# First-layer head: where the root is applied, when weights and two pieces of side work are issued

**Profiler page.** The page is one execution under the profiler, slowest core; times in us unless marked ns, Lnnn a source line. Parts: engine busy times, 40 slices in busy tenths (PEclk is TensorE's granted clock), DMA queues, the critical chain, the costliest instruction groups (busy, mean ns, idle before and its releaser), DMA issues.

```text
span 2876.2 us, 45726 instructions; the slowest of 8 cores (2866.5 to 2876.2 us)
## 1 busy us (share of the span) xinstructions
PE 2808.3 (98%) x16060; PEld 1560.2 (54%) x16060; DVE 1397.1 (49%) x2503; ACT 812.3 (28%) x1325; POOL 312.1 (11%) x564
## 2 busy tenths in 40 slices
PE   7799999999999999999999999999999999999998
PEld 2355555544466655555565555464445665555545
DVE  3632245666677733223542323466667775232345
ACT  4301113533533320110331010245335333101024
POOL 1001000311221100100010000012112111000000
PEclk9899999999999999999999999999999999999999
DMA  9033120564354421321052220244543353222122
GB/s 195 10 51 59 30 37 1 84 100 68 58 93 71 85 37 23 55 35 30 1 89 37 37 37 16 37 67 74 81 82 60 67 85 57 37 37 37 16 59 89
DMA packets 91853, 160.13 MB, mean 56 GB/s; under 512 B 13040, under 2 KB 19952, under 8 KB 91632
## 3 DMA queue, kind: packets, MB, share of 16 engines
q0 software_dynamic: 74880, 136.35, 29.7%
q1 hardware_dynamic: 16608, 20.81, 2.4%
q10 hardware_dynamic: 144, 0.06, 0.0%
HBM read 284.76 MB, written 8.86 MB: 102 GB/s over the span
## 4 chain that ended last, share of the span: by engine, by line
PE 90%; DVE 3%; ACT 3%; issue 2%; DMA 2%; POOL 0%; DVEq 0%; ACTq 0%; SPq 0%; POOLq 0%
PE pb L215 90%; DMA h<-x 1%; DVE n L206 1%; DMA ring<-ffn_w_gate 1%; DVE vb L198 1%; ACT sq L194 1%; ACT L195 0%; ACT vb L870 0%; DVE h L206 0%; DVE cv L206 0%; DVE sq L198 0%; ACT stmp L194 0%; DVE stmp L198 0%; ACT rs L195 0%; ACT L870 0%
## 5 line engine op out<-in xcount | busy, mean ns | idle before, releaser
L215 PE MATMUL pb<-n,ring 128*128 128x384 bf16 (+2 forms) x11008 | 1935.2, 337 | 40.4 <-ACT n L194 13.8
L215 PEld LDWEIGHTS pb<-n,ring 128*128 128x128 bf16 x11008 | 1066.4, 98 | 880.7 <-issue 65.9
L215 PE MATMUL pb<-act,ring 128*128 128x512 bf16 (+2 forms) x3520 | 620.6, 338 | 3.7 <-DVE act L198 3.7
L198 DVE TENSOR_TENSOR act<-pb,stmp 128x384 bf16<-128x384 f32 (+2 forms) x424 | 245.4, 583 | 754.8 <-PE pb L215 661.6
L194 ACT ACTIVATE stmp<-pb 128x384 f32<-128x384 f32 (+2 forms) x424 | 213.4, 510 | 1201.6 <-PE pb L215 1173.3
L215 PEld LDWEIGHTS pb<-act,ring 128*128 128x128 bf16 x3520 | 343.8, 98 | 276.2 <-issue 6.6
L206 DVE SCALAR_TENSOR_TENSOR h<-pb,h 128x512 f32<-128x512 f32 (+2 forms) x560 | 317.8, 585 | 322.3 <-PE pb L215 322.0
L194 ACT ACTIVATE sq<-h 128x1024 f32<-128x1024 f32 (+3 forms) x140 | 119.8, 863 | 251.9 <-DVE h L206 236.5
L212 POOL DMA_DIRECT2D ring<-ffn_w_gate x88 | 47.3, 537 | 1107.8 <-PE pb L215 1087.6
L212 POOL DMA_DIRECT2D ring<-w_in x192 | 101.7, 538 | 395.8 <-PE pb L215 371.2
L206 DVE SCALAR_TENSOR_TENSOR cv<-xg,cv,cv 128x512 f32<-128x512 f32 (+3 forms) x160 | 103.4, 646 | 81.2 <-ACT cv L194 56.0
(11 more groups left out here) (84 smaller groups left out, 1085.8 us busy)
## 6 DMA issues: line engine op xcount, KB each, us to landing
ring<-w_in POOLq DMA_DIRECT2D x192, 256.0 KB, 5.7
ring<-ffn_w_gate POOLq DMA_DIRECT2D x88, 256.0 KB, 4.7
ring<-ffn_w_up POOLq DMA_DIRECT2D x88, 256.0 KB, 5.6
ring<-ffn_w_down POOLq DMA_DIRECT2D x88, 256.0 KB, 4.8
ring<-w_v POOLq DMA_DIRECT2D x32, 256.0 KB, 5.6
ring<-w_out POOLq DMA_DIRECT2D x32, 256.0 KB, 4.7
h<-x SPq DMA_DIRECT2D x8, 512.0 KB, 11.4
y<-h SPq DMA_DIRECT2D x8, 512.0 KB, 2.9
```

The lines of the kernel that those rows point to most:

```text
L198: return lambda e: e.tensor_tensor(out=out, in0=in0, in1=in1, op=op)
L215: return lambda e: e.matmul(out, lhsT=lhsT, rhs=rhs, start=start, stop=stop)
```

**Old kernel.**

| what | value |
| --- | --- |
| time, median of 3 runs (lowest) | 2877.07 us (2876.31) |
| the profiled execution's own time / span of its slowest core | 2877.21 us / 2876.2 us |
| TensorE (PE) busy | 2808.3 us, 98% |
| VectorE (DVE) / ScalarE (ACT) busy | 1397.1 us, 49% / 812.3 us, 28% |
| chain that ended last, share on PE | 90% |
| first matmul of tile 2 starts at | 106.16 us |

**Task.**

```python
def rms_norm(x, g):
    y = x * lax.rsqrt(jnp.mean(x * x, axis=-1, keepdims=True) + EPS)
    return y * g
def swiglu(x, w_gate, w_up, w_down):
    return (jax.nn.silu(x @ w_gate) * (x @ w_up)) @ w_down
...
def hybrid_layer(x, ...):                      # two layers
    h = x + 0.5 * swiglu(rms_norm(x, ffn1_norm), ffn1_w_gate, ffn1_w_up, ffn1_w_down)
    z = rms_norm(h, mix_norm) @ w_in + b_in
    u, v, gate_b, gate_c, x_in, g_a, g_b = jnp.split(z, SPLITS, axis=-1)
    u = gelu(u)
    v = layer_norm(gelu(v), v_ln_gain, v_ln_bias)   # samples' v is an output as well
    ...                                             # chunk mixing, short conv, gates, output projection
    h = h + m @ w_out
    h = h + 0.5 * swiglu(rms_norm(h, ffn2_norm), ffn2_w_gate, ffn2_w_up, ffn2_w_down)
    return h, new_buf, v
```

**Modification.** Four edits. In the first third of the first layer's first MLP, the second multiplication by the root moves from each `act` block of tiles 0 and 1 to each of their down sums (an extra VectorE operation per down sum, one less per block). At the start, the weights behind the first two wait for the second load of `x` and not the third, the last two ring slots are filled after the constants, and tile 0's scaled copies go from ScalarE to VectorE. In the last third of every MLP but the final one, no piece of `chain` is emitted between the gate and up products of the last tile, but for the first block. The statistics and the output of the samples' `v` come one stage later.

```diff
-        def work(pe_ns, dve_ns, ahead=1600.0, hold=False):
+        def work(pe_ns, dve_ns, ahead=1600.0, hold=0):
             sst["credit"] = min(sst["credit"] + pe_ns - dve_ns, ahead)
             sst["t"] += pe_ns
-            while not hold and sst["credit"] > 0:
-                if chain and sst["t"] - sst["last"] >= chain[0][1]:
+            while hold != 2 and sst["credit"] > 0:
+                if chain and hold == 0 and sst["t"] - sst["last"] >= chain[0][1]:
                     sst["credit"] -= pop_chain()
...
-            P.wait_tokens("pool", [first[2]])
-            wq.limit = None
+            P.wait_tokens("pool", [first[1]])
+            wq.limit = 16
             wq.pump()
             constants()
...
             for c in range(8):
-                scaled(0, c)
+                P.emit("dve", i_ts(n[:, c, 0:sz], h[:, c, 0:sz], cv[:, 0, 80 + c:81 + c], None, ALU.mult),
+                       reads=[hR[c][0], cvR[0]], writes=[nR[0][c]])
                 P.emit("act", i_act(buf[:, c, :], h[:, c, 0:sz], AF.Square), reads=[hR[c][0]], writes=[bR[c]])
-                if 1 <= c <= 6:
-                    P.emit("dve", i_tt(buf[:, 0, :], buf[:, 0, :], buf[:, c, :], ALU.add), reads=[bR[0], bR[c]], writes=[bR[0]])
+                if c >= 2:
+                    P.emit("dve", i_tt(buf[:, 0, :], buf[:, 0, :], buf[:, c - 1, :], ALU.add), reads=[bR[0], bR[c - 1]], writes=[bR[0]])
...
                     P.emit("act", i_act(st[:, 0:sz], st[:, 0:sz], AF.Silu), reads=[sR], writes=[sR])
-                    P.emit("dve", i_tt(st[:, 0:sz], bb[:, 0:sz], st[:, 0:sz], ALU.mult), reads=[bRb, sR], writes=[sR])
-                    P.emit("dve", i_tt(act[:, j, t0:t0 + sz], st[:, 0:sz], r, ALU.mult), reads=[sR, rR], writes=[actR[j][ti]])
+                    P.emit("dve", i_tt(act[:, j, t0:t0 + sz], bb[:, 0:sz], st[:, 0:sz], ALU.mult), reads=[bRb, sR], writes=[actR[j][ti]])
...
+                    if ti == 1:
+                        wq.limit = None
...
-                        work(pe_ns(sz, 16), tt_ns(sz, 3))
+                        work(pe_ns(sz, 16), tt_ns(sz, 2))
...
-                        work(pe_ns(sz), tt_ns(sz, 1.5))
+                        work(pe_ns(sz), tt_ns(sz))
...
-                    hold = gi == len(GROUPS) - 1 and j == j1 - 1
+                    hold = 0
+                    if gi == len(GROUPS) - 1:
+                        hold = 2 if j == j1 - 1 else (1 if ti == NT - 1 and not norm.final and j > j0 else 0)
...
+                        if late:
+                            st = stmp[ui % 2]
+                            sR = stR[ui % 2]
+                            ui += 1
+                            P.emit("dve", i_stt(st[:, 0:sz], b[:, 0:sz], 0.5, E["rs"][ti][:, 0:sz], ALU.mult, ALU.mult),
+                                   reads=[bR, E["rsR"][ti]], writes=[sR])
+                            P.emit("dve", i_tt(h[:, c, t0:t0 + sz], h[:, c, t0:t0 + sz], st[:, 0:sz], ALU.add),
+                                   reads=[sR, hR[c][ti]], writes=[hR[c][ti]])
+                            work(pe_ns(sz, nj), stt_ns(sz, 2))
+                            continue
                         work(pe_ns(sz, nj), stt_ns(sz))
...
-                    if half == 1 and ix == 5:
+                    if half == 1 and ix == 6:
                         sample_stats()
-                    if half == 1 and ix == 6:
+                    if half == 1 and ix == 7:
                         sample_out()
```

**Effect.** New time over old: 0.9981, so close to no change.

The changed kernel takes 2871.71 us (median of 18 runs), the kernel before 2877.07 us (18 runs): a ratio of 0.9981, 95% interval 0.9973 to 0.9989, so it is 5.4 us faster (3 to 8 us), where 14 had been forecast.

A forecast was written before the change was run, and what follows sets the result against it. It took TensorE to bound the whole span, leaving only its idle time, mostly in the head, limited by transfers, then VectorE's chain. 5.5 + 1 + 3 + 4 + 1.5 = 15, less one: 14 us, so 2863 us, range 2854 to 2872.

The forecast's parts named there:

- the head: Stretch up to tile 2's start: 5.5 us from VectorE's chain, 1 us from the clock, 3 us from starting weights sooner.
- the samples' statistics one stage later: Second half's v stage: saves nearly all of PE's 4.5 us wait for vs, in two pieces; counted as 4 us.
- the hold of the norm chain: Last narrow pairs: saves most of 3.7 us of waits for act, less the chain's cost elsewhere; 1 to 2 us.
- less one: Whole kernel: 1 us taken off the sum of 15 for waits that only move, leaving 14 us.
- one VectorE operation less in each of tile 1's eight blocks: Head, tile 1: a 0.69 us operation removed per block, all on VectorE's in-order chain; 5.5 us saved.
- the earlier weights: Kernel's start: weights begin some 4 us before 16.31 us but delay x's last two loads; 3 us saved.
- The clock term: Around tile 2's start: a shorter idle stretch spares part of the low clock, 0.72 before and 0.83 after; about 1 us.
- The rival of the prediction: Tile 3's norm ahead of tile 2's copies, plus bunched held chain, outweigh gains: about 2884 us; no separate chance given.
- the larger credit: Rival's first part, before tile 2: more credit per block lets tile 3's norm, with table loads, precede tile 2's copies.
- the held chain would bunch: Rival's second part: held norm work bunches at the next stage's start; with the first part, about 2884 us.

**Why the prediction was off: the head as sized, the two other edits turned into new waits.**

Forecast were 14 us, 9.5 from the head, 4 from the samples' statistics one stage later and 1.5 from the hold of the norm chain, less one. The head brought 11 us by itself, the samples nothing, and the hold took 7 us back: undoing it alone took the changed kernel from 2870.8 to 2863.8 us. That is the main cause of the shortfall. (11 less 7 is not 5.4 because the kernel before stood at 2876.5 us beside the result and at 2874.7 us beside the run with the head alone.)

**The head: right.** The forecast counted 5.5 us for one VectorE operation less in each of tile 1's eight blocks, 1 us for the clock and 3 us for the earlier weights, 9.5 us in all. The changed kernel starts the first matmul of tile 2 8.7 us sooner on the median core and still leads by 9.2 us at the end of the first MLP; the head's edits alone took the time from 2874.7 to 2863.6 us, 11.1 us. Moving the root alone won 6 us between tile 1's root and tile 2. The earlier weights (the first of those behind the first two issued at 12.47 us and not 16.31) together with tile 0's copies on VectorE won some 2 to 3.5 us at tile 1's root; which of the two did it was not tried, so the forecast's 3 us for the weights is borne out only as a sum. On the slowest core PE's one long wait before tile 2 stayed 13.1 us: PE arrived sooner by as much as VectorE finished sooner. The clock term of 1 us did not come: the granted clock was 0.70 in the idle stretch and 0.85 behind it, against 0.72 and 0.83. The Trainium skill ("TensorE: Matmul & The Clock Gate", "Part 1: The HAM clock gate") says that the array's clock follows how busy it has recently been; the trace agrees, with a granted clock of 0.70 in a stretch in which PE worked 1.55 of 14.6 us. The long idle piece was moved, not shortened. The one before it, for tile 2's norm sums, did shrink, from 5.78 to 2.72 us, and on this core the 32 matmuls behind it then took 7.07 and not 9.22 us, at granted clock 1.00. But that only lengthened the wait behind them: from those sums to tile 2 the changed kernel's cores took 20.8 to 21.4 us, with the clock low there (PE busy 9.5 us, then 11.5 us of wait) or full (7.8 and 13.1). VectorE's chain set the time, and its 23.8 us of before became 21.

**The samples' statistics one stage later: wrong, 0 us and not 4.** The step that failed was to take the removal of PE's two waits for `vs` (4.5 us) as time saved. With and without this edit, the head's edits took 2863.8 and 2863.6 us. PE ran through, reached the second half's mixer 4 us sooner and stood there for `u` (PE's timeline of the changed kernel: start, us, operation, idle before):

```profile
790.76 8.97 PE L215 MATMUL pb<-n,ring 128*128 128x384 bf16 x40 [4.98 <-ACT u L195]
```

ScalarE makes `u` after the last `vln` of the v stage (the part in which `v` of eight 128-token tiles is made with `w_v`, once for each half of the tokens; the mixer proper follows). In the kernel before, the first `u` began 44.9 us after the stage's first matmul, in the changed kernel 45.6 us. PE's eight tiles of the stage take some 3.5 us each, while ScalarE's and VectorE's relay has tiles 3.8 to 6.6 us apart towards its end (the starts of VectorE's first step on each: 765.6, 771.3, 777.9 and 781.7 us): PE stood early or it stood late. Taking tile 1's root (two table loads) out of this stage brought `u` only 1.7 us nearer and left a wait of 4.3 us, so ScalarE's load is a small part; that the handing back and forth paces the rest is read from the timeline, where each of the two engines waits for the other in turn, and was not tested by shortening it.

**The hold of the norm chain: wrong in sign, and the main cause of the shortfall.** The change keeps the norm's squares, sums and root of tiles 3 and 4 from being emitted among the last tile's gate and up products. The forecast took 1 to 2 us saved, from the waits for `act`, "less what the chain costs where it then goes". The step that failed is the second half of that term: of 3.7 us of waits 1 to 2 were to be left, so the price was put at some 2 us, without a row of the stage into which the work would go. Measured, the waits for `act` shrank by 1.4 us, and the edit as a whole lost 7 us. Undoing the hold took the changed kernel from 2870.8 to 2863.8 us; with the hold kept only where no mixer follows it took 2864.0 us, against 2870.3 us for the changed kernel beside it.

One stage shows where the time goes. From the first matmul of the first half's v stage to that of the second half's, every kernel without the hold there takes 225.7 to 225.9 us, on every core and in both layers (one core of the kernel before took 227.5 in layer 1). The changed kernel takes 226.7 to 228.6 us in layer 1 and 227.0 to 229.8 in layer 2; on its slowest core 2.5 and 3.0 us are lost so, 5.5 of the 7. Three things were to be read ahead of it:

First, the wait for `act` and the stall behind it were hidden under transfers. The mixer's first matmuls need all eight `w_v`, which start only when the last tile's blocks release their slots. Layer 2, kernel before; the first two rows are the first and the last `w_v` issued, the third the stage's start (start, us, engine, operation, idle before):

```profile
1911.45 0.53 POOL L212 DMA_DIRECT2D ring<-w_v  x1 [108.54 <-PE pb L215]
...
1918.79 0.53 POOL L212 DMA_DIRECT2D ring<-w_v  x1 [0.40 <-issue]
...
1929.50 20.88 PE L215 MATMUL pb<-ring,n 128*128 128x512 bf16 x96 [0.77 <-DVE h L206]
```

and the times from issue to landing of the eight `w_v`, least, median and most:

```profile
DMA to landing us min/median/max: 4.7/7.8/10.4
```

The last was issued at 1918.79 and took 10.4 us, so it landed at 1929.2; PE began at 1929.50. The profile put PE's 0.77 us down to `h`, but w_v set the start. This holds for the slower half of the cores (0, 2, 5 and 7), whose `w_v` landed 17.7 to 18.8 us after the first was issued; on the four others, one of each pair 0 and 1, 2 and 3, 4 and 5, 6 and 7, they landed after 13.6 to 14.5 us and lay there for 2.5 us or more. The changed kernel, same rows and same core:

```profile
1901.73 0.53 POOL L212 DMA_DIRECT2D ring<-w_v  x1 [108.62 <-PE pb L215]
...
1908.21 0.53 POOL L212 DMA_DIRECT2D ring<-w_v  x1 [0.40 <-issue]
...
1921.16 26.02 PE L215 MATMUL pb<-ring,n 128*128 128x512 bf16 x112 [3.58 <-DMA ring<-w_v]
```

```profile
DMA to landing us min/median/max: 5.0/8.5/12.6
```

The last landed at 1920.8. PE had finished its down sums 11.1 us sooner than before (1917.6 against 1928.7) and started the v stage 8.3 us sooner. The last `w_v` was issued 0.9 us closer to the first, and yet landed 19.1 us after it, not 17.7. (In layer 1 it was 19.0 us against 19.2, so next to nothing was won there either.) Keeping `w_in`'s transfers away from them, with the hold left in, took the wait for `w_v` from 7.1 to 3.0 us and the time to 2864.5 us; no run did this without the hold, so part of these 6 us may be won there too. The Trainium skill says ("DMA: Bandwidth & Descriptors", "Issuing engines are not separate DMA queues") that transfers end up on the same 16 DMA engines and interleave, whichever engine issues them; the trace agrees, with times to landing that grow from 5.0 to 12.6 us over these eight and a busy share of 0.92 at 134 GB/s from the first issue to the last landing.

Second, the held work comes back in a stage that has no room for it. Squares, sums, the root and the copies of tiles 3 and 4 then run in the first half's v stage, another relay, and PE meets a wait for `u` that the kernel before didn't have there:

```profile
1954.07 10.48 PE L215 MATMUL pb<-n,ring 128*128 128x512 bf16 x40 [2.04 <-ACT u L195]
```

This is core 4, layer 2. All eight cores show 0.9 us in layer 1. Applied to the kernel before by itself, the hold brought such waits of 0.9 to 2.1 us on every core in both layers.

Third, PE's idle time can cost clock. First the slowest core, core 5, behind its wait of 3.58 us for `w_v`; then core 4 behind its wait of 2.04 us for `u`, and core 1 of the same execution behind one of 2.03 us (window, length, then busy us and count of PE, weight loads, VectorE, ScalarE and GpSimd, PE's granted clock, DMA share, GB/s):

```profile
1922.00:1925.00 3.00, 3.00 (x8) 1.06 (x7) 0.69 (x1) 0.00 (x0) 0.00 (x0) 0.50 1.10 161
...
1954.00:1964.00 10.00, 9.93 (x39) 4.23 (x40) 7.77 (x14) 3.54 (x6) 4.24 (x9) 0.83 1.12 209
...
1954.00:1964.00 10.00, 10.00 (x51) 4.70 (x50) 8.25 (x14) 3.13 (x6) 3.59 (x7) 1.00 1.12 208
```

Core 5 ran at half clock (1.2 GHz) for a while. Core 4 took 10.48 us for the forty matmuls of 128x512 behind its wait, core 1 only 8.79 us at full clock:

```profile
1952.90 8.79 PE L215 MATMUL pb<-n,ring 128*128 128x512 bf16 x40 [2.03 <-ACT u L195]
```

So the same wait of 2 us brought half clock on one core and not on the other, and such a loss is some 1.7 us. From one v stage's start to the next core 4 took 229.8 us and not 225.9: 3.9 us lost, of which the wait is 2.0 and the slower matmuls 1.7. No kernel without the hold showed a lowered clock between these two points of layer 2, on any core. With `w_in` held back and the hold left in, seven of the eight cores lose only 1.1 to 1.5 us there, little more than the wait for `u` itself.

Only behind the first layer's second MLP, where gate and up products follow whose weights are in the ring, was there a gain: 1.2 to 1.3 us on every core. It is too small to be seen in the time.

**The rival of the prediction.** It feared that the larger credit would put tile 3's norm ahead of tile 2's copies, and that the held chain would bunch behind the stage: 2884 us. The first did not happen: no table load came among tile 2's copies, tile 3's squares stood ahead of most of them in both kernels, and the gain arrived. The second did happen and took more than half of what the head won by itself (6 to 7 of 11 us).

**What stays open.** Over the undisturbed executions the hold costs the median core 4.4 us and the slowest 7: the spans of the eight cores lie 10.0 us apart in the changed kernel and 5.6 us without the hold. The hold by itself doesn't make this spread. It is 9.6 us in the kernel before and 8.7 with the root moved alone, both without the hold, and 4.4 us with the hold left in and `w_in`'s transfers kept from `w_v`'s. That it fell when these transfers were kept apart points to them, but what makes it wasn't found. The spread may also be why the hold alone on the kernel before, which had the spread already, measured 1.0002 (0.9977 to 1.0026), but no run shows that.

**What to carry to other kernels.**

A wait of the bound engine is worth its length only if nothing else ends just behind it: before counting it, work out when the next stage's own inputs land (issue plus time to landing) and when the slower engines reach their first output there, counted from the stage's start. If either comes just ahead of today's start (here the last `w_v` landed 0.3 us before it), removing the wait only renames it. A wait that is left can also lower the clock behind it, here by 1.7 us a time on some cores. Deferred work has a destination; price it there, above all when the destination is a stage in which two other engines hand tiles to each other, and prefer cuts like the one VectorE operation per block, which shorten the chain that ends last.

**What the runs showed of the hardware that had not been expected.**

On the slowest core, where PE's blocks came 0.9 us tighter the transfers behind them took longer: the last `w_v` of layer 2 needed 12.6 us from issue to landing and not 10.4, at the same 256 KB, and that of layer 1 12.5 and not 11.8 us. The first of the eight needed 4.7 to 5.2 us there. The same transfer differs as much from core to core: in the kernel before the last `w_v` of layer 2 needed 6.3 to 7.2 us on cores 1, 3, 4 and 6 and 10.4 to 11.5 us on cores 0, 2, 5 and 7, whose first one was issued 4.7 to 7.1 us later than that of the other core of their pair.

A table load on ScalarE cost 1.28 us and no more. This is the second v stage of the changed kernel (start, us, operation):

```profile
769.55 0.69 ACT L194 ACTIVATE vs<-vs 128x128 f32<-128x128 f32 x2
770.27 1.28 ACT L195 ACT_TABLE_LOAD   x1
771.56 0.69 ACT L195 ACTIVATE rs<-pb,epsb 128x512 f32<-128x512 f32 x1
```

The operation behind it starts 1.29 us after the load. The Trainium skill ("ScalarE: Activation LUTs", "What ACT_TABLE_LOAD costs") gives 1.28 us for the load and 1.38 us more for a drain; here the trace shows the first and not the second, and the measurement decides.
